# Four cache pages to a unit, projected samples in column groups, odd key pages by GpSimd

**Profile.** How to read it: one execution, slowest core, us unless ns; L and a number is a source line. 1 busy time by engine, 2 the same in 40 slices (tenths; PEclk the granted TensorE clock), 3 DMA queues, 4 the chain that set the end, 5 groups by cost and what they waited for, 6 DMA issues and landing times.

```text
span 1242.7 us, 16600 instructions
## 1 busy us (share of the span) xinstructions
PE 790.4 (64%) x5936; PEld 480.6 (39%) x5936; DVE 715.8 (58%) x1624; ACT 116.3 (9%) x228; POOL 525.5 (42%) x542
## 2 busy tenths in 40 slices
PE   5999988887886453787788783345033333333874
PEld 4857865565863221365654670112011001100311
DVE  2274422142748468878784459776968786545411
ACT  3131111110211000011110010001000000000001
POOL 0000011000000235277655327777767777777553
PEclk9999899888997565779988886578555566665588
DMA  8520267777937899999999979999999999999976
GB/s 323 176 70 22 74 221 235 232 236 233 391 116 229 266 399 401 371 410 408 409 374 379 383 269 362 409 378 396 410 409 383 409 364 392 409 410 409 371 289 253
DMA packets 121971, 393.83 MB, mean 317 GB/s; under 512 B 14450, under 2 KB 14579, under 8 KB 116899
## 3 DMA queue, kind: packets, MB, share of 16 engines
q0 software_dynamic: 76032, 276.86, 56.9%
q1 hardware_dynamic: 45858, 115.93, 27.2%
HBM read 389.32 MB, written 3.41 MB: 316 GB/s over the span
## 4 chain that ended last, share of the span: by engine, by line
PE 31%; POOL 21%; DMA 20%; issue 10%; SPq 10%; DVE 7%; ACT 1%; POOLq 0%; DVEq 0%
POOL ring L1261 21%; DMA ring<-in_expert_v,idx 10%; PE pR L717 8%; SPq L583 5%; PE pS L820 5%; SPq L584 5%; PE pR L709 4%; PE pR L1041 4%; DVE ring L1761 3%; DMA ring<-in_expert_u,idx 3%; PE pR L1070 2%; DMA cache<-in_w_pq 2%; DMA amr<-in_state_wkv 1%; PE pS L792 1%; DMA ring<-in_w_pq 1%
## 5 line engine op out<-in xcount | busy, mean ns | idle before, releaser
L1261 POOL DMA_INDIRECT ring<-in_expert_u,idx x256 | 247.9, 968 | 383.8 <-DVEq L1670 213.5
L1761 DVE CUSTOM_DVE_ANT_0 ring<-ring,pS 128x1024 f32<-128x1024 f32 x256 | 305.0, 1219 | 117.3 <-DMA ring<-in_expert_u,idx 112.4
L820 PE MATMUL pS<-ring,hx 128*32 128x512 f32 x1024 | 191.5, 877 | 248.7 <-DMA ring<-in_expert_v,idx 247.7
L1261 POOL DMA_INDIRECT ring<-in_expert_v,idx x256 | 249.8, 976 | 113.7 <-issue 74.1
L820 PEld LDWEIGHTS pS<-ring,hx 128*32 128x32 f32 x1024 | 39.7, 139 | 365.6 <-issue 363.4
L1240 POOL TENSOR_TENSOR amr<-amr,const 128x512 f32<-128x512 f32 x10 | 12.6, 1268 | 196.3 <-DVEq L1426 133.6
L717 PE MATMUL pR<-ring,xT 128*128 128x256 f32 (+1 forms) x288 | 65.0, 387 | 1.8 <-DVE hx L1339 1.8
L799 PE MATMUL pS<-ring,hx 128*2 128x128 f32 x672 | 35.0, 353 | 32.4 <-DMA ring<-in_cache_v 32.2
L717 PEld LDWEIGHTS pR<-ring,xT 128*128 128x128 f32 (+1 forms) x288 | 45.7, 161 | 19.9 <-DVE hx L1339 2.2
L709 PE MATMUL pR<-xT,ring 128*128 128x264 f32 x224 | 52.1, 397 | 1.0 <-DVE xT L1297 1.0
L1449 DVE TENSOR_TENSOR amr<-amr,pR 128x512 f32<-128x512 f32 x40 | 26.2, 684 | 45.3 <-PE pR L905 45.1
(11 more groups left out here) (308 smaller groups left out, 1180.0 us busy)
## 6 DMA issues: line engine op xcount, KB each, us to landing
ring<-in_cache_k SPq DMA_DIRECT2D x84, 256.0 KB, 2.9
ring<-in_cache_v SPq DMA_DIRECT2D x84, 256.0 KB, 6.0
ring<-in_w_in SPq DMA_DIRECT2D x13, 1024.0 KB, 4.9
cache<-in_cache_k SPq DMA_DIRECT2D x44, 256.0 KB, 3.1
cache<-in_cache_v SPq DMA_DIRECT2D x44, 256.0 KB, 6.3
ring<-in_w_pq SPq DMA_DIRECT2D x8, 1024.0 KB, 10.6
ring<-in_w_out SPq DMA_DIRECT2D x4, 1024.0 KB, 6.0
ring<-in_expert_u,idx POOLq DMA_INDIRECT x256, 7.8
```

Source lines behind the costliest of these rows:

```text
L820: i = mm(pS[32 * j:32 * j + 32, 1024 + hf * 512:1536 + hf * 512], wT(t, k // 4)[:, k % 4, j, :], row[:, hf * 512:(hf + 1) * 512], start=k ...
L1261: tg.indirect_dma_start(ring[:, s, :], None, A["expert_u"] if kind in ("u", "su") else A["expert_v"], bass.IndirectOffsetOnAxis(ap=ids[:, ...
L1761: tv.tensor_tensor_reduce(out=row, in0=row, in1=pS[:, 0:D_MODEL], scale=1.0, scalar=0.0, op0=ALU.mult, op1=ALU.add, accum_out=actv[:, n:n ...
```

**Starting point.**

- time, median of 3 (lowest to highest): 1240.72 us (1236.02 to 1243.39)
- profiled execution, its own time / its span: 1244.55 us / 1242.7 us
- busy: TensorE, VectorE, GpSimd, ScalarE: 790.4, 715.8, 525.5, 116.3 us
- mean granted TensorE clock: 0.767 of full speed
- moved by DMA: 393.83 MB, mean 317 GB/s
- queue of GpSimd's transfers: 276.86 MB, 56.9% of 16 engines' span
- queue of the others: 115.93 MB, 27.2%

**Computes.**

```python
def project(x, norm_g, w_in, pos):
    p = rms_norm(x, norm_g) @ w_in                       # 1024 -> 3328
    q, k, v = jnp.split(p[..., W_RWKV_IN:], 3, axis=-1)  # 8 heads of 64
    ...
def moba_sample(q, k, v, cache_k, cache_v, page_table):  # 8 samples, 16 pages of 128 rows each
    kmean = jnp.mean(cache_k[pt_full].reshape(bd, n_full, MOBA_BLOCK, h, dh), axis=2)
    gate = jnp.einsum('bshd,bnhd->bshn', q, kmean)
    _, sel = lax.top_k(gate, n_sel)                      # 3 of 8 blocks
    ...
    return moba_attend(q, k_own, v_own, own_mask, k_sel, v_sel, ok)

def merge_and_ffn(x, r_out, a_out, w_out, norm_ffn, w_pq, sub_keys, expert_u, expert_v):
    h = x + jnp.concatenate([r_out, a_out], axis=-1) @ w_out
    return h + peer_ffn(rms_norm(h, norm_ffn), w_pq, sub_keys, expert_u, expert_v)

def peer_ffn(...):    # product keys: 8 heads x 16 experts for each token
    q = (x @ w_pq).reshape(n, 8, 2, 128); s = jnp.einsum('nhpd,pkd->nhpk', q, sub_keys)
    sv, si = lax.top_k(s, 16)
    ...
    act = gelu(jnp.einsum('cd,chkd->chk', xc, expert_u[ic]))
    return jnp.einsum('chk,chkd->cd', gc * act, expert_v[ic])
```

**Change tried.** A unit of four pages is now used at once, with matmuls of 512 columns. For keys one matmul takes one of four groups of heads over all four pages; for values one matmul takes one page, with 32 columns of weights (the products that are wanted are picked out later, in the transposing job OT, now one for each sample). The projection of the 8 samples puts the eight chunks of the contraction into four groups of PE columns, and a new job, qks, adds the four groups. GpSimd no longer makes the masks of tile 0, which VectorE now does, and reads the odd pages of the keys with an indirect transfer; SyncE reads the even pages of the keys and all pages of the values. ORDER, STEPS and TRANSFERS are made anew; pieces of ORDER are shown. ScalarE copies the results of the values once for each sample instead of once for four.

```diff
+POOL_UNITS = 32
...
 ORDER = [
...
-    ("ss", 3), ("exp1",), ("kksqrt",), ("qkv", 0, 2), ("qkv", 1, 2), ("qkv", 2, 2), ("qkv", 0, 0), ("qkv", 1, 0),
...
-    ("cache", 35, 1), ("sc", 0, 3), ("cache", 36, 0), ("cache", 36, 1), ("PT", 3), ("cache", 37, 0), ("PV", 3),
...
+    ("ss", 3), ("exp1",), ("kksqrt",), ("qkv", 0, 0), ("qkv", 1, 0), ("qkv", 2, 0), ("bon", 0), ("bon", 1),
+    ("bon", 2), ("bon", 3), ("qkv", 0, 2), ("qkT", 0, 0), ("qkT", 0, 1), ("exp2",), ("qks", 0), ("qkv", 1, 2),
...
+    ("OT", 0), ("cache", 37), ("sc", 0, 0), ("qT", 0, 2), ("qT", 0, 3), ("cache", 38), ("sc", 0, 1), ("cache", 39),
+    ("cache", 40), ("OT", 1), ("qT", 0, 4), ("qT", 0, 5), ("PV", 2), ("sc", 0, 2), ("cache", 41), ("qT", 0, 6),
+    ("cache", 42), ("cache", 43), ("cache", 44), ("OT", 2), ("qT", 0, 7), ("cache", 45), ("sc", 0, 3), ("cache", 46),
...
+    ("OT", 6), ("cache", 61), ("cache", 62), ("cache", 63), ("OT", 7), ("vI", 0), ("aexp", 3), ("PT", 3), ("PV", 3),
...
+        def unit_of(n):
+
+            return (n % 8, n // 8) if n < 32 else ((n - 32) // 4, n % 4)
+
+        def on_pool(n, j):
+            return n < POOL_UNITS and j % 2 == 1
+
+        def pages_due(n, odd):
+
+            return 16 * sum(on_pool(m, j) == odd for m in range(n % 3, n + 1, 3) for j in range(4))
+
+        def page_free(eng, n):
+            if n in (1, 2):
+                filled(eng, last_use({1: 11, 2: 12}[n]))
+            elif n > 2:
+                eng.wait_ge(cache_used, n - 2)
...
-            def load_pages(n, hf):
-
-                b, g = (n % 8, n // 8) if n < 32 else ((n - 32) // 4, n % 4)
-                if n in (1, 2) and hf == 0:
-                    filled(sp, last_use({1: 11, 2: 12}[n]))
-                elif n > 2:
-                    sp.wait_ge(cache_used, 2 * (n - 3) + hf + 1)
-                for j in (2 * hf, 2 * hf + 1):
+            def load_pages(n):
+
+                page_free(sp, n)
+                b, g = unit_of(n)
+                for j in range(4):
+                    if on_pool(n, j):
+                        continue
                     k = sp.value_load(pg[0:1, b * NPAGE + 4 * g + j:b * NPAGE + 4 * g + j + 1], min_val=0, max_val=N_POOL - 1)
                     sp.dma_start(page(n, j), A["cache_k" if n < 32 else "cache_v"][bass.ds(k, 1)].rearrange("a p n -> p (a n)"))\
-                        .then_inc(cache_in[2 * (n % 3) + j // 2], 16)
+                        .then_inc(even_in[n % 3], 16)
...
+                if t == 2:
+                    for hf in range(2):
+                        load = QKV_LOAD + 2 * part + hf
+                        w_arrived(pe, load)
+                        for c in range(KC):
+                            q = 32 * (c % 4)
+                            i = mm(b[q:q + 32, hf * 256:(hf + 1) * 256], xT[:, c, T - 32:T], wslot[W_SLOT[load]][:, c, :],
+                                   start=c < 4, stop=c >= 4, skip_group_check=True)
+                    end(job, i)
+                    return
                 end(job, project(b, n, lambda c: xT[:, c, t0:t0 + n], QKV_LOAD + 2 * part))
+
+            def j_qks(job, part):
+
+                evacuated(pe, ("qkv", part, 2))
+                b = begin(job)
+                o = C_OFF["four32"] + 24
+                end(job, mm(b[0:NB, :], const[:, o:o + NB], tmpY[:, :], start=True, stop=True))
...
-            def half_unit(n, hf):
-
-                b, g = (n % 8, n // 8) if n < 32 else ((n - 32) // 4, n % 4)
-                if n == 0 and hf == 0:
+            def cache_unit(n):
+
+
+                b, g = unit_of(n)
+                if n == 0:
                     pe.wait_ge(q_spread, 1)
-                if n in (16, 24) and hf == 0:
+                if n in (16, 24):
                     pe.wait_ge(k_copied, g - 1)
-                if n == 32 and hf == 0:
+                if n == 32:
                     pe.wait_ge(k_copied, 4)
                     for h in range(4):
                         evacuated(pe, ("PTs", h))
                     evacuated(pe, ("poD",))
-                pe.wait_ge(cache_in[2 * (n % 3) + hf], 32 * (n // 3 + 1))
+                if n >= 40 and g == 0:
+                    pe.wait_ge(o_copied, b - 1)
+                pe.wait_ge(even_in[n % 3], pages_due(n, False))
+                if n < POOL_UNITS:
+                    pe.wait_ge(odd_in[n % 3], pages_due(n, True))
                 if n < 32:
-                    rhs = page(n, 2 * hf, 2).rearrange("p (a c t) -> p a c t", a=2, c=4)
-                    o = 1024 + (g % 2) * 512 + hf * 256
+                    rhs = page(n, 0, 4).rearrange("p (a c t) -> p a c t", a=4, c=4)
+                    o = 1024 + (g % 2) * 512
                     for c in range(4):
-                        i = mm(pS[32 * c:32 * c + 32, o:o + 256], Qz[:, c, b, :], rhs[:, :, c, :],
-                               start=(b == 0 and hf == 0), stop=b == NB - 1, skip_group_check=True)
+                        i = mm(pS[32 * c:32 * c + 32, o:o + 512], Qz[:, c, b, :], rhs[:, :, c, :],
+                               start=b == 0, stop=b == NB - 1, skip_group_check=True)
                     i.then_inc(cache_used, 1)
                 else:
-                    o = 1024 + b * P
-                    for j in (2 * hf, 2 * hf + 1):
-                        for c in range(4):
-                            i = mm(pS[32 * c:32 * c + 2, o:o + P], PTs[:, 4 * g + j, 16 * c + 2 * b:16 * c + 2 * b + 2],
-                                   page(n, j)[:, c * P:(c + 1) * P], start=(g == 0 and j == 0), stop=False,
-                                   skip_group_check=True)
+                    o, heads = 1024 + (b % 2) * 512, slice(32 * (b // 4), 32 * (b // 4) + 32)
+                    for j in range(4):
+                        i = mm(pS[32 * j:32 * j + 32, o:o + 512],
+                               PTs[:, 4 * g + j, heads], page(n, j),
+                               start=g == 0, stop=g == 3 and j > 0, skip_group_check=True)
                     i.then_inc(cache_used, 1)
-                    if g == 3 and hf == 1:
-                        for c in range(4):
-                            i = mm(pS[32 * c:32 * c + 2, o:o + P], small[:, 32 * c + 2 * b:32 * c + 2 * b + 2],
-                                   vN[0:NB, 2, c * P:(c + 1) * P], start=False, stop=True, skip_group_check=True)
-                        i.then_inc(o_done, 1)
+                    if g == 3:
+                        mm(pS[0:32, o:o + 512], small[:, heads],
+                           vN[0:NB, 2, :], start=False, stop=True, skip_group_check=True).then_inc(o_done, 1)
...
-            def masks(tt):
-
-                for lvl in range(1, 6):
-                    for hg in range(2):
-                        hs = slice(4 * hg, 4 * hg + 4)
-                        pool.wait_ge(x_init, 2 * tt + hg + 1)
-                        if lvl > 1:
-                            filled(pool, ("P", tt, lvl - 1, hg))
-                        tg.tensor_tensor(MTl[:, hs, :], MT[:, hs, :],
-                                         bc(C(f"lvl{lvl}U").unsqueeze(1), P, 4, P), ALU.mult).then_inc(lvl_mask, 1)
-
-            pool.wait_ge(const_in, 16)
-            masks(0)
+            pool.wait_ge(rows_ready, 1)
+            for n in range(POOL_UNITS):
+                page_free(pool, n)
+                b, g = unit_of(n)
+                for j in range(4):
+                    if on_pool(n, j):
+                        k = b * NPAGE + 4 * g + j
+                        tg.indirect_dma_start(page(n, j), None, A["cache_k" if n < 32 else "cache_v"].rearrange("a p n -> (a p) n"),
+                                              bass.IndirectOffsetOnAxis(ap=page_rows[:, k:k + 1], axis=0))\
+                            .then_inc(odd_in[n % 3], 16)
...
+            def page_indices():
+
+                dve.wait_ge(page_in, 16)
+                L(tv.tensor_copy(actv[:, :], pg[:, :]))
+                L(ts_(actv[:, :], actv[:, :], float(PAGE), C("row", 1), ALU.mult, ALU.add))
+                tv.tensor_copy(page_rows, actv[:, :]).then_inc(rows_ready, 1)
...
```

More of the change, by code:

```diff
@@ L81, in constants @@
     put("eps", np.full((P, 1), NORM_EPS))
+    put("row", i)
     put("dup64", i % DH == np.arange(DH)[None])
@@ new lines @@
+    ("PV", 1), ("cache", 16), ("own",), ("TZ", 0, 0), ("cache", 17), ("TZ", 0, 1), ("A", 0, 0, 3), ("cache", 18),
+    ("A", 0, 0, 4), ("cache", 19), ("A", 0, 1, 3), ("cache", 20), ("A", 0, 1, 4), ("U", 0), ("cache", 21), ("ys", 0),
+    ("dS", 0), ("cache", 22), ("qkT", 1, 0), ("qkT", 1, 1), ("cache", 23), ("U", 1), ("ys", 1), ("cache", 24),
+    ("dS", 1), ("cache", 25), ("yi", 0, 0), ("cache", 26), ("yi", 0, 1), ("cache", 27), ("mean", 0), ("cache", 28),
+    ("var", 0), ("cache", 29), ("cache", 30), ("cache", 31), ("S", 2), ("h", 0, 0), ("h", 0, 1), ("sexp",),
@@ new lines @@
+    (0, "level_mask", 0, 4, 1), (0, "level_add", 0, 3, 0, "XP"), (0, "level_add", 0, 3, 0, "XPT"),
+    (0, "level_add", 0, 3, 1, "XP"), (0, "level_add", 0, 3, 1, "XPT"), (0, "level_mask", 0, 5, 0),
```

(123 more changed lines are left out.)

194 lines of the change are left out of this document (76 added, 118 removed), and 57 rows, old and new, of tables (ORDER, STEPS).

**Outcome.** Faster: a run takes 1.3% less time than it did.

The changed kernel takes 1225.84 us (median of 4 runs, 1217.9 to 1227.73), beside 1240.51 us for the kernel before (4 runs). The medians differ by 15 us. The ratio of the two kernels, taken over all their runs, is 0.9869, with a 95% interval of 0.9826 to 0.9913, which is 16 us. Either is less than half of the 35 us that were forecast. The profiled execution took 1217.9 us, with a span of 1216.1 us; it is the fastest of its runs, so that its own lengths flatter the kernel by some 8 us.

What follows compares the result with a forecast made beforehand. SyncE's page issue was taken to bound the key stage, and the DMA engines everything from the first gather on. Routing 10 us earlier plus 23 us from the DMA-bound stage gave 33 us, some 1205 us; range 1160 to 1236 us.

Steps and rivals of the forecast that it cites:

- The limit of the keys: While keys come in, SyncE's issue was taken as the limit: one page each 1.1 us, about 235 GB/s.
- 12 us from the samples' projection: Three samples' projections on the chain, 7.0 us each, become 1.8 us plus 0.9 us for summing groups: about 12 us saved.
- 20 us from the keys, as TensorE was nearly full: Key stage: two issuers allow a page every 0.55 us, but TensorE waited for keys only 23 us; 20 us taken.
- The values give back 20 us: Values stay at 1.1 us a page; tile 0's score job 3 behind 14 value units returns some 20 of 32 us.
- 23 us from the stage behind the first gather: DMA-bound stage from first gather to end: 8 value units instead of about 17, so 9 MB less, 23 us.
- The strongest way to slower, a gap of 50 us ahead of tile 1's gathers: Tile 1's later recurrence and routing make its gathers wait; 50 us would give about 1257 us; chance of slower overall 0.08.

**Why the prediction fell short.**

The forecast was 1205 us, in a range of 1160 to 1236 us. The kernel after took 1225.84 us: faster, inside the range, but 15 us where 35 were forecast. The main cause of the gain is that the key pages have two issuers: with SyncE issuing all of them the changed kernel took 1.0163 of the time before, not 0.9869. The main cause of the shortfall is that the DMA engines stood partly idle behind the first gather, at 0.18 of their time from 430 to 450 us where the kernel before had 1.03. A change of VectorE's list alone, with nine products instead of one before the state steps and the first weights spread earlier, brought the ratio to 0.9719.

- **The limit of the keys: right.** The forecast read that SyncE issued a page each 1.1 us while the DMA engines carried 235 GB/s. With GpSimd issuing half, the stage ran at 325 to 347 GB/s and 0.92 to 0.98 of the DMA engines' time; with SyncE alone it fell back to 233 GB/s. The Trainium skill's page "Perfetto Trace Analysis", section "DMA Optimizations", says that where descriptor generation is the bottleneck, balancing transfers over the engines that can issue them may help. Here SyncE and "issue" were 93% of the chain of waits from 170 to 230 us before, and dividing the pages helped, for the keys and then for the values.
- **12 us from the samples' projection: the length of one was right, what it saved in all was not measured.** A projection fell from 7.0 to 1.86 us on the chain, with 0.4 to 0.9 us for the sum of groups. The Trainium skill's page "TensorEngine Tiling (Array Packing)", section "When to Use Tiling", names fourfold column tiling for a stationary side of 32 columns; here it gave 7.0 / 1.86, about 3.8 times. The key units in the ring's places were first used at 154.5 instead of 171.9 us, 17 us earlier, to which the new order adds its part. No run had the projection alone.
- **20 us from the keys, as TensorE was nearly full: mis-sized, and the sum came out by luck.** From the first of these units to the end of tile 0's output projection it was 135 us (171.9 to 306.7) and is 111 us (154.5 to 265.3), 24 us less. But in the changed kernel the second issuer alone was worth 43 us on this path and 36 us of the whole time; without it the path took 154 us, 19 us more than in the kernel before, as the new order puts the output projection (16 us) behind the last key unit and not among them. So 24 is what a gain of 43 and a loss of 19 leave, and no term of the forecast had either. TensorE was a weaker brake than its busy time said: it was busy for 101 us with the jobs of this stage while it waited for pages, at a granted clock of 0.75 to 0.92, and for 85 us with the same jobs when they came faster, at 0.96 to 1.00.
- **The values give back 20 us: about right, and for one reason more.** The output projection ended 41 us earlier, the first gather only 16.5 us earlier (422.9 to 406.4). The forecast named the score job behind 14 value units. The larger wait was another: VectorE waited 64 us for the samples' output jobs, 46 us of it ahead of the first gather, as its list mixes them with the routing, and 17 us for score jobs. With the output copies on ScalarE and the value units as they were, the first gather came at 374.7 us.
- **23 us from the stage behind the first gather: this step failed.** It took the stage as filled by DMA from end to end, so that bytes loaded earlier are time saved. More left it than forecast: 57 value pages were issued behind the first gather before (14 units, not 17) and 5 after (one unit, not 8), so 13 units of 1 MB instead of 9, some 34 us at 399 GB/s. Yet from the first gather to the end it took 809.7 us instead of 819.8 in the profiled executions, 10 us less; by the median times, 15 us with the first gather 16.5 us earlier, it was no shorter. The value pages had filled the DMA engines while VectorE was busy with state steps. Once they were done before, the two pauses of the gathers, 416 to 431 us and 432 to 447 us, left the DMA engines nearly idle from about 427 to 447 us, and a third did so from 495 to 500 us. Of a lead of 19.9 MB at 430 us the kernel after lost 9 MB by 500 us, which is 23 us at 400 GB/s.
- **The strongest way to slower, a gap of 50 us ahead of tile 1's gathers: not seen.** From 700 to 900 us the DMA share was 0.97, where it had been 0.94. The longest pauses of the gathers between 690 and 770 us were 14.6 and 20.2 us, before they had been 23.4 and 14.8 us. The gap came at the start of tile 0's gathers instead.

With both losses treated, the values given two issuers and the products put before the state steps, the kernel took 1179.9 us, 0.9492 of the time before. Not all of it is explained. Moving the first gather 29 to 35 us earlier, by taking the output copies from VectorE, gave nothing clear of the runs' spread: the gathers then stood for 43 us, as VectorE waited for the states and for TensorE, and with the state steps moved back for 27 us, as it waited for the first gelu. And of the 20 us that the rest of the change costs, only the place in the traces is known, not the share of each part.

**What to carry to other kernels.**

In a stage that is full by DMA share, ask which transfers fill it and what else waits there. If a change takes a background stream out of it, what is left may run with pauses that the stream had hidden, and the bytes moved ahead are not time saved. When one engine issues all pages at a fixed pace below what the DMA engines can carry, a second issuer is worth trying on each stream that has the same pace, and a wait removed on one in-order list should be followed on the lists of the others. And when a change has several parts, a sum that agrees with the forecast may hide two terms that do not; here the run with one part put back showed it.

**What the runs showed of the hardware.**

- One page load of SyncE with a page number from a table took 1.1 us to issue, near 235 GB/s for pages of 256 KB. The DMA engines' busy share at that rate was already 0.77 to 0.79, and with half of the pages issued by GpSimd it was 0.98 at 347 GB/s: a share of 0.78 did not mean that only a fifth more could be moved.
- GpSimd was busy 0.95 us with an indirect load of 128 rows of 2 KB and 0.94 us with one of 128 rows of 4 KB; the gathers of 4 KB rows came every 1.24 us, one after another. The key stage, of 2 KB rows, reached 325 to 347 GB/s at a DMA share of 0.92 to 0.98; the gathers of 4 KB rows reached 408 to 411 GB/s from 460 to 490 us, at 1.02 to 1.03.
- Value units of 32 columns of weights and 512 columns of data (8 matmul records, 1.98 us) cost on the chain what the units of 2 columns and 128 columns of data did in two halves (16 records each, 1.03 to 1.07 us), both at a granted clock near 0.50 of full speed. The granted clock was 0.52 to 0.53 in each 50 us from 350 to 500 us, where TensorE was busy for at most 31 of 50 us.
